# Streaming a two-layer trunk's weights in transfers of 1 MB instead of 512 KB

**Profiler page.** How to read it: one execution, slowest core, us unless ns; L and a number is a source line. 1 busy time by engine, 2 the same in 40 slices (tenths; PEclk the granted TensorE clock), 3 DMA queues, 4 the chain that set the end, 5 groups by cost and what they waited for, 6 DMA issues and landing times.

```text
span 3108.7 us, 48479 instructions
## 1 busy us (share of the span) xinstructions
PE 2846.7 (92%) x17315; PEld 2165.7 (70%) x17315; DVE 1643.1 (53%) x2172; ACT 1080.5 (35%) x1367; POOL 167.2 (5%) x209
## 2 busy tenths in 40 slices
PE   6899888888999999999878998888889999999997
PEld 1588555567788888888615785555667888888885
DVE  0465555545655555555505655555456555555554
ACT  0244322223444444444203442222334444444442
POOL 1000021200000000000010001211000000000000
PEclk9899988999999999999988998888999999999998
DMA  9765666654466666666496655666545666666662
GB/s 365 243 184 153 201 230 219 218 173 154 143 188 189 188 187 188 188 187 189 136 330 214 173 163 185 224 220 223 182 134 163 189 189 187 187 189 189 188 189 88
DMA packets 317238, 600.45 MB, mean 193 GB/s; under 512 B 23184, under 2 KB 29288, under 8 KB 316584
## 3 DMA queue, kind: packets, MB, share of 16 engines
q1 hardware_dynamic: 309488, 592.90, 60.5%
q10 hardware_dynamic: 7608, 5.60, 0.6%
HBM read 595.28 MB, written 3.15 MB: 193 GB/s over the span
## 4 chain that ended last, share of the span: by engine, by line
PE 76%; issue 9%; DVE 8%; DMA 5%; ACT 1%; POOL 1%; DVEq 1%; SPq 0%; ACTq 0%; POOLq 0%
PE bank L758 74%; DMA rawW<-in_w_ada 5%; PE bank L1110 1%; DVE xs L1291 1%; DVE sigaa L1556 0%; DVE ksq L1469 0%; DVEq L286 0%; DVE AE L1495 0%; ACT L563 0%; DVE BF L1495 0%; DVE tf L1272 0%; SPq L335 0%; POOL qst L667 0%; DVE x L1293 0%; DVE cs L1453 0%
## 5 line engine op out<-in xcount | busy, mean ns | idle before, releaser
L1219 DVE TENSOR_TENSOR loW<-rawW,hiW 128x1024 fp32r<-128x1024 f32 x592 | 724.6, 1225 | 737.0 <-ACT hiW L376 736.5
L376 ACT ACTIVATE hiW<-rawW 128x1024 fp32r<-128x1024 f32 x592 | 627.1, 1061 | 961.9 <-PE bank L758 960.2
L758 PE MATMUL bank<-hiW,actH 128*128 128x512 f32 (+1 forms) x2304 | 901.1, 391 | 17.5 <-DVE loW L1219 14.9
L758 PE MATMUL bank<-loW,actH 128*128 128x512 f32 (+1 forms) x2304 | 894.1, 388 | 0.0
L758 PE MATMUL bank<-hiW,actL 128*128 128x512 f32 (+1 forms) x2304 | 893.9, 388 | 0.0
L758 PEld LDWEIGHTS bank<-hiW,actH 128*128 128x128 f32 x2304 | 436.2, 189 | 107.9 <-DVE loW L1219 15.1
L758 PEld LDWEIGHTS bank<-hiW,actL 128*128 128x128 f32 x2304 | 435.6, 189 | 89.0
L758 PEld LDWEIGHTS bank<-loW,actH 128*128 128x128 f32 x2304 | 435.9, 189 | 88.1 <-issue 1.0
L758 PE MATMUL bank<-rawW,csR 128*32 128x512 f32 x1536 | 304.3, 659 | 73.9 <-DMA rawW<-in_w_ada 45.9
L758 PE MATMUL bank<-hiW,ffH 128*128 128x512 f32 x704 | 281.5, 400 | 3.2 <-DVE ffL L1589 3.2
L758 PE MATMUL bank<-hiW,ffL 128*128 128x512 f32 x704 | 280.9, 399 | 0.0
(11 more groups left out here) (245 smaller groups left out, 2230.7 us busy)
## 6 DMA issues: line engine op xcount, KB each, us to landing
rawW<-in_w_ada SPq DMA_DIRECT2D x384, 512.0 KB, 6.8
rawW<-in_w_gate SPq DMA_DIRECT2D x176, 512.0 KB, 3.7
rawW<-in_w_up SPq DMA_DIRECT2D x176, 512.0 KB, 3.6
rawW<-in_w_down SPq DMA_DIRECT2D x176, 512.0 KB, 3.6
rawW<-in_w_in SPq DMA_DIRECT2D x144, 512.0 KB, 3.6
rawW<-in_w_out SPq DMA_DIRECT2D x64, 512.0 KB, 3.6
rawW<-in_w_in SPq DMA_DIRECT2D x16, 160.0 KB, 2.3
x<-in_x_prompt SPq DMA_DIRECT2D x1, 1024.0 KB, 7.0
```

The source lines that it names most:

```text
L376: act.activation(hiW[:, c % LEAD, :, 0:width], rawW[:, c % SLOTS, :, 0:width], ACT.Copy).then_inc(hi_ready, 1)
L758: return pe.matmul(out, a, b, start=start, stop=stop, skip_group_check=True)
L1219: TT(loW[:, slot, :, 0:width], rawW[:, slot, :, 0:width], hiW[:, c % LEAD, :, 0:width].bitcast(F32), ALU.subtract).then_inc(lo_ready, 1)
```

**Starting point.**

- median of 3 runs: 3113.27 us (3110.25 to 3113.85)
- the profiled execution, its own time: 3110.29 us
- its span in the trace: 3108.7 us
- TensorE busy (matmuls): 2846.7 us, 92%
- VectorE, ScalarE busy: 1643.1 us (53%), 1080.5 us (35%)
- weights' queue: 592.90 MB, 60.5% of 16 engines' span
- chain that ended last: PE 76%, issue 9%, DVE 8%, DMA 5%

**Task.**

```python
def layer(x, mod, P, l, rope, ctx_k, ctx_v, s0):
    sh_a, sc_a, g_a, sh_f, sc_f, g_f = jnp.split(mod, N_MOD, axis=-1)   # mod = silu(c) @ w_ada[l] + b_ada[l]
    h = rmsnorm(x, ng[0]) * (1 + sc_a) + sh_a
    proj = h @ P['w_in'][l]                                             # 2048 x 4768
    q, k, v, cb, cc, ch, ur = jnp.split(proj, SPLIT_IN, axis=-1)
    ...
    o = jnp.concatenate([attn, conv, rw], axis=-1) @ P['w_out'][l]      # 2048 x 2048
    x = x + g_a * rmsnorm(o, ng[1])
    h = rmsnorm(x, ng[2]) * (1 + sc_f) + sh_f
    ff = (jax.nn.silu(h @ P['w_gate'][l]) * (h @ P['w_up'][l])) @ P['w_down'][l]   # 2048 x 5632 x 2048
    return x + g_f * rmsnorm(ff, ng[3]), k, v, S
```

**Modification.** Each transfer now fills two neighbouring buffers, four blocks of 128 rows, where it filled one buffer with two. It waits until both chunks that held them are used, and its end is signalled on the semaphore of the even buffer; whoever waits for a chunk waits on that one. Chunks stay the unit of all that ScalarE, VectorE and TensorE do. The last tile of `w_in` goes in pairs too.

```diff
--- before.py
+++ after.py
@@ -331,17 +331,17 @@
 
             def load(q, c, src, width=NW):
 
-                sp.wait_ge(chunk_used, q * 4 + (c + 1))
-                sp.dma_start(rawW[:, c % SLOTS, :, 0:width], src).then_inc(raw_full[c % SLOTS], 16)
+                sp.wait_ge(chunk_used, q * 4 + (c + 2))
+                sp.dma_start(rawW[:, c % SLOTS:c % SLOTS + 2, :, 0:width].rearrange("p s k n -> p (s k) n"),
+                             src).then_inc(raw_full[c % SLOTS], 16)
 
             def load_tile(q, w, n0, width=NW):
-                for c in range(CPT):
-                    load(q, c, w[:, 2 * c:2 * c + 2, bass.ds(n0, width)], width)
+                for c in range(0, CPT, 2):
+                    load(q, c, w[:, 2 * c:2 * c + 4, bass.ds(n0, width)], width)
 
             def load_down(q, w, j):
-                for c in range(2 * OUT_TILES):
-                    n0 = (c // 2) * NW
-                    load(q, c, w[:, bass.ds(j * 4 + 2 * (c % 2), 2), n0:n0 + NW])
+                for n in range(OUT_TILES):
+                    load(q, 2 * n, w[:, bass.ds(j * 4, 4), n * NW:(n + 1) * NW])
 
             with sp.Fori(0, LAYERS) as l:
                 wada, win, wout, wgate, wup, wdown = (A[n][l].rearrange("(k p) n -> p k n", p=P) for n in (
@@ -371,7 +371,7 @@
             def hi(q, c0, c1, width=NW):
 
                 for c in range(c0, c1):
-                    act.wait_ge(raw_full[c % SLOTS], q * 8 + 16 * (c // SLOTS + 1))
+                    act.wait_ge(raw_full[c % SLOTS // 2 * 2], q * 8 + 16 * (c // SLOTS + 1))
                     act.wait_ge(chunk_used, q * 4 + (c + 1 + SLOTS - LEAD))
                     act.activation(hiW[:, c % LEAD, :, 0:width], rawW[:, c % SLOTS, :, 0:width],
                                    ACT.Copy).then_inc(hi_ready, 1)
@@ -428,7 +428,7 @@
                 for i in range(i0, i1):
                     t = i // CPT
                     width = WIN_LAST if t == WIN_TILES - 1 else NW
-                    act.wait_ge(raw_full[i % SLOTS], qw * 8 + 16 * (t + 1))
+                    act.wait_ge(raw_full[i % SLOTS // 2 * 2], qw * 8 + 16 * (t + 1))
                     act.wait_ge(chunk_used, qw * 4 + (i + 1 + SLOTS - LEAD))
                     act.activation(hiW[:, i % LEAD, :, 0:width], rawW[:, i % SLOTS, :, 0:width],
                                    ACT.Copy).then_inc(hi_ready, 1)
@@ -781,7 +781,7 @@
             def ada_chunks(q, c0, c1, b):
 
                 for c in range(c0, c1):
-                    pe.wait_ge(raw_full[c % SLOTS], q * 8 + 16 * (c // SLOTS + 1))
+                    pe.wait_ge(raw_full[c % SLOTS // 2 * 2], q * 8 + 16 * (c // SLOTS + 1))
                     for n in range(2):
                         k = 2 * c + n
                         strip = 32 * (k % 4)
```

**Forecast.** Transfers were taken to set the pace in the two modulation-matrix stretches, TensorE in the long matmul stages. A 5 us gain from fewer transfer ends less 2 us for last pairs gave about 3 us off: 3110 us, range 3100 to 3119.

**Effect.** The kernel needs nearly the same time, 0.35% more.

The changed kernel takes 3121.70 us (median of 13 runs, 3108.74 to 3130.90); the kernel before took 3110.88 us beside it (13 runs, 3105.57 to 3116.81). The ratio is 1.0035, with a 95% interval of 1.0022 to 1.0048: slower, outside the forecast range. The profiled execution took 3121.91 us, its span is 3120.3 us.

The account below looks back on a forecast made before the run.

Parts of the forecast that it names:

- The gain is fewer ends of transfers, 5 us.: Transfer-bound modulation-matrix stretches: halving transfers saves half of 1/17, 3% of 174 us, if a completion costs as much as a row.
- The last pair costs about 1 us a layer, and the engines stay full.: Transfer-bound stretches: DMA engines stay full; both chunks of the last pair are worked after it lands, 2 us in all.
- In the matmul stages, no new wait.: Long matmul stages: refill 3.0 + 1.4 us later, yet about 9 us remain for a landing estimated at 5.1 us.
- The recurrence.: Stage where single chunks fill gaps: no term in the net sum, only a few us if coarser refill runs engines dry.
- The sentence on the slower side: At turns to transposes and in the recurrence, coarser refill may run engines dry: about 3125 us; chance of slower 0.13.
- eight turns to transposes: Where TensorE turns from chunks to a finished tile's transposes: 1 us at each of 8 if engines run dry.
- How it would cost.: At turns to transposes and in the recurrence: coarser refill lets the DMA engines run dry, making about 3125 us.

**Why the prediction was wrong.**

**The main cause.** The loss is made in the recurrence, four iterations in each layer in which TensorE takes chunks of `w_ada` between its own small matmuls. With pairs in the recurrence alone the kernel took 1.0028 of the time before; with pairs everywhere else and singles there, 0.9991. A pair lands as one, so the even chunk comes about 1.4 us later than alone, and in that stage some chunks are used as they land: TensorE's waits for weights rise from 3.4 to 13.5 us over eight iterations. Single transfers that were only issued as late as pairs left these waits at 3.2 us and took 1.0008 of the time.

**How the waits become time.** In the changed kernel they are themselves hidden. The first part of an iteration, two batches of chunks up to the first product with `KR`, is ended by VectorE: eight of them take 138.9 us before and 138.4 us after, and all but the first of each layer 17.6 to 17.7 us. What shows is behind them: the stretch with the products of `KR`, 4.74 us at full clock, runs partly at the 1.2 GHz level (half clock) in five of eight iterations instead of two, and takes 46.7 us in all instead of 41.9. That is 4.9 us of the 11.6 between the two profiled spans. With extra matmuls in TensorE's idle places before that stretch, it ran at full clock in all eight iterations. With that work, pairs in all but the fourth of an iteration's four tiles showed no cost (3167.6 us, against 3165.3 with singles everywhere).

**What the rest is.** Of the 11.6 us, 8.7 lie in the two recurrences (10.1 more in the first layer's, 1.4 less in the second's), and the others before and between them. Beside the 4.9 us of the KR stretches there are two places where TensorE waited for code, that is, for nothing that the profile shows, until shortly behind a packet of the instruction queue. Both are in the first layer. In the third iteration TensorE took 11.80 us instead of 9.44 from the first to the seventh chunk of the fourth tile. In the fourth iteration, within the doubling levels (chains of small matmuls behind the KR stretch), it took 6.71 us instead of 4.47 between two chunks. The lines of the second place, before and after:

```profile
641.30 0.68 PE L758 MATMUL bank<-X,tmp 64*64 64x64 f32 x16
642.70 0.68 PE L758 MATMUL bank<-X,tmp 64*64 64x64 f32 x16 [0.72 <-issue]
```

```profile
649.20 0.68 PE L758 MATMUL bank<-X,tmp 64*64 64x64 f32 x16
651.97 0.68 PE L758 MATMUL bank<-X,tmp 64*64 64x64 f32 x16 [2.09 <-issue]
```

Against these 4.6 us stands a wait for code that only the kernel before has, in the second layer's fourth iteration (5.20 us there, 3.83 after). So in this pair of profiles the waits for code add about 3.2 us, somewhat less than the clock of the KR stretches. More of them is not needed for a loss: without the extra matmuls and with singles for the fourth tile alone, the one that is loaded during the levels, the waits for code were as long as before (2.2 us) and the kernel still took 1.0033.

**What stays open.** That waiting for weights lowers the clock of the KR stretch is argued from three things, and not shown apart from all else. The first is the run with extra matmuls, though these also gave the transfers 7 us more in each iteration. The second is a count of KR stretches over 5 us: 2 of 8 in each of the three kernels whose waits for weights are short (the one before, the one with singles in the recurrence alone, and the one with late single transfers), and 5 or 6 of 8 in each of the three with long ones (pairs everywhere, in the recurrence alone, and in all but one tile of it). The third is the same count by iteration: in these six profiles the KR stretch is over 5 us in 12 of the 13 iterations where TensorE waited over 1.5 us for weights ahead of it, and in 11 of the other 35.

How much of the loss goes this way is open too. On the average of three and three profiles the recurrences take 610.0 and 621.3 us, and 5.3 of these 11.3 us lie in the KR stretches: about half. The recurrences' length goes with the time at half clock in them: 116, 144 and 157 us at half clock for 601, 611 and 618 us without pairs there, 156, 162 and 171 us for 620, 619 and 624 with them. Among the runs of one kernel, too, the time follows the mean clock (the changed kernel's fastest run took 3108.7 us at 0.942, its slowest 3130.9 us at 0.934). But at the same mean clock of 0.950 three runs with pairs in the recurrence alone took 3118 to 3125 us, and three of the kernel before 3111 to 3116. Whether that is because it matters where the half clock falls, or because something else adds to it, no run here tells.

**Point by point.**

- *"The gain is fewer ends of transfers, 5 us."* This term was wrong: it is nought. The packets on the weights' queue fell from 309488 to 300400, and the queue's busy share from 60.5 to 57.0%, but the transfer-bound stretch kept its pace, a chunk every 1.36 us and 379 GB/s. The price of an end was guessed to be that of a 2 KB row, and no row had shown it. The Trainium skill, "DMA: Bandwidth & Descriptors", "Rules for kernel authors", asks for 1 MiB or more in one transfer for the highest bandwidth; the trace here differs, since with several transfers in flight 512 KB moves as fast.
- *"The last pair costs about 1 us a layer, and the engines stay full."* Right in kind: they stay full (379 and 364 GB/s), and the last tile's rows of the first layer are ready at 105.14 us instead of 104.62. The granted clock there fell to 0.82 and 0.63. Until the last pair this costs nothing, because the transfers set the pace; the transposes behind it, at half clock, took 3.58 us instead of 1.95. No loss is left of that in the whole time: with pairs there and singles in the recurrence the kernel took 0.9991.
- *"In the matmul stages, no new wait."* Right: 787.5 and 786.9 us of TensorE's time in the same 820 us.
- *The recurrence.* This is the step that failed. The sum went through the transfer-bound and the matmul-bound stages and gave the third kind of stage no term, so the even chunk's later landing there stood at nothing; with pairs there alone the kernel took 1.0028, the whole loss. The sentence on the slower side named it, with "a few us", at 0.13. That its 3125 us in all comes close to the 3121.7 measured is luck: 8 of its us were for eight turns to transposes, and the kernel with pairs at those turns and singles in the recurrence lost nothing. In the trace before, the seventh and eighth chunk of most iterations' first batch start within 0.7 us of their landing; there a landing 1.4 us later had to show.
- *How it would cost.* The slower side was thought of as engines running dry and TensorE waiting. Waiting is what happens, yet in the changed kernel the waits for weights are hidden behind VectorE; of what is paid, the traces put about half on the clock of the stretch behind them, and a part on waits for code. The Trainium skill, "TensorE: Matmul & The Clock Gate", "HAM oscillation — how this bites in real kernels", tells of matmuls that start at the slow clock each time behind a wait for data. The traces agree in part: the long KR stretches have 0.56 to 0.73, behind 1.2 to 3.4 us of waits for weights in the changed kernel; but in the kernel before the two long ones stand behind 0 and 0.6 us, so a long one comes without them as well.

**What to carry to other kernels.**

Before making transfers larger, look for the chunks that are used as they land: there the larger piece delays its first half by the time of its second, and a rate that several transfers in flight have already filled gains nothing. A wait that is hidden behind another engine may still cost, through the TensorE clock of the work behind it; so compare the granted clock of the stretch after the wait, not the mean clock of the program, which also fell in a kernel that lost nothing (0.942 against 0.953, at 0.9991 of the time). And look for waits with no releaser in a loop of small matmuls: they can be waits for code, and larger transfers can lengthen them.

**What the runs showed of the hardware that was not expected.**

TensorE's code comes in DMA packets, and these can come late behind the weights. With extra matmuls in the recurrence's loop, 1 MB transfers made TensorE wait 10.2 us in two recurrences where 512 KB transfers made it wait 1.3 us; single transfers for just the tile that is loaded during the doubling levels brought it to 0.4 us, and the kernel from 3177.5 to 3167.6 us. In all the profiles together, each of the 20 such waits over 0.25 us ended 2.2 to 2.6 us behind the start of a 16 KB packet of the instruction queue. The Trainium skill, "Runtime: NRT & Kernel Launch", "Instruction fetch mechanics", says that code is fetched in blocks of 16 KiB and that the cost is mostly hidden; the packets' size agrees, and here it was not hidden.

The time of one and the same kernel varies with its half-clock stretches: the changed kernel's 13 runs spread over 22 us and follow the mean clock, as said. Where the stretches fall differs between profiles too: the second layer's first iteration of the recurrence took 73.7 us with 18.4 us at half clock in the profiled execution of the kernel before, and 69.0 us with 2.7 us in that of the kernel with singles in the recurrence and pairs elsewhere.
